# Issue order in a hybrid decoder layer: centred rows ahead of rotated keys, gating ahead of key sums, and a later wait for masked scores

## The diff under test

VectorE makes the centred rows before the rotated keys, and the addition to the state after the square sums and the decayed values. GpSimd makes the second norm's power first, then the query sums, the gating, and the key sums. The third block of gate weights is scaled after the mixing loop, between `silu` items 5, 6 and 7, and no more in iteration 16. The first gate product is issued before the wait for the last masked scores; the up product stays behind it.

```diff
@@ GpSimd, mixing loop
             for i in range(2, NORD):
-                if i > 3:
-                    q_sum(i)
                 if i >= 4:
                     rsqrt2(i - 3)
                 if i > 3:
+                    q_sum(i)
+                if i > 2:
+                    gate_centred(i - 1)
+                if i > 3:
                     k_sum(i)
                 if i > 2:
-                    gate_centred(i - 1)
                     gn_rsqrt(i - 1)
                     state_decay(i - 1)
@@ TensorE, gate_up(k)
                 if k == 0:
                     w.wait_ge("dve_s0t", 8)
-                    w.wait_ge("dve_pt", 2 * last)
...
                 ins.then_inc(S["pe_gate"], 1)
+                if k == 0:
+                    w.wait_ge("dve_pt", 2 * last)
                 for kc in range(8):
                     ins = e.matmul(PB[bu][:, :c1 - c0], lhsT=GU[:, f % 3, kc, 128:256],
@@ ScalarE, mixing loop and after
-                if i in (12, 14, 16):
+                if i in (12, 14):
                     scale_gu((i - 12) // 2, 0, 8)
...
             silu(5)
             scale2(last)
-            for k in range(6, NGU):
+            scale_gu(2, 0, 4)
+            silu(6)
+            scale_gu(2, 4, 8)
+            for k in range(7, NGU):
                 silu(k)
@@ VectorE, mixing loop
                 if i > 2:
                     head_sums(i - 1)
+                    centre(i - 1)
                 if i > 3:
                     rope_k(i)
                 if i > 2:
-                    centre(i - 1)
+                    square_sums(i - 1)
+                    decayed_values(i)
                     state_add(i - 1)
-                    decayed_values(i)
-                    square_sums(i - 1)
                     normed_rows(i - 1)
```

## What the kernel has to compute

```python
def _layer(x, ...):                      # x (N, L, 1024); 2048 prompt rows + 16 meta rows per core, 64 sample rows
    z = rmsnorm(x) @ w_in
    b_gate, c_gate, h, q, k, v, g = split(z)          # 512 columns each
    conv_out = b_gate * causal_conv3(c_gate * h)
    # retention, 8 heads of 64, chunks of 128 rows
    q, k = rope(q), rope(k) / 8
    intra = (q @ k.T * decay) @ v ; cross = (q * q_decay) @ S
    S = gamma_L * S + (k * k_decay).T @ v
    o = intra + cross
    o = (o - mean(o)) * rsqrt(var(o) + GN_EPS) * ret_norm_g      # per head
    x = x + concat(conv_out, silu(g) * o) @ w_out
    xn = rmsnorm(x)
    return x + (silu(xn @ w_gate) * (xn @ w_up)) @ w_down        # D_FF 2816
```

## Where the time went without the edit

| | |
|---|---|
| median of 3 runs (813.63 to 814.2) | 814.14 us |
| profiled execution, and its span on core 7 | 814.5 us, 812.6 us |
| spans of the other cores | 809.3 to 810.7 us |
| busy: TensorE, VectorE, ScalarE, GpSimd | 96%, 43%, 38%, 24% |
| 160:260, 100 us: TensorE, VectorE, GpSimd busy | 100.00, 77.23, 73.30 us |
| 140:160: TensorE busy, granted clock | 17.31 of 20 us, 0.91 |
| 320:340: TensorE busy, granted clock | 18.59 of 20 us, 1.00 |
| decayed values (L1293); state add (L1380, L1381) | 0.69 us; 0.40 + 0.42 us |
| gating (L658); power of the group norm (L650) | 1.27 us; 1.65 us |
| eight scalings of one gate block (L1146) | 3.29 us |

### One profiled run, no edit

The page is one execution under the profiler, slowest core; times in us unless marked ns, Lnnn a source line. Parts: engine busy times, 40 slices in busy tenths (PEclk is TensorE's granted clock), DMA queues, the critical chain, the costliest instruction groups (busy, mean ns, idle before and its releaser), DMA issues.

```text
span 812.6 us, 14018 instructions; the slowest of 8 cores (809.3 to 812.6 us)
## 1 busy us (share of the span) xinstructions
PE 783.9 (96%) x4948; PEld 422.2 (52%) x4948; DVE 352.3 (43%) x575; ACT 311.5 (38%) x630; POOL 197.0 (24%) x240
## 2 busy tenths in 40 slices
PE   3999999899999999999999999999999999999996
PEld 2786454455555454555555555555555544444444
DVE  4687667787787686422222222222222213322222
ACT  3487222455555566424344343434434111111111
POOL 5015116877865645200000101000000000000000
PEclk9999999999999999999999999999999999999999
DMA  8885957245656443155253342513120023233311
GB/s 176 164 253 127 190 88 134 72 148 143 166 136 136 123 127 79 53 166 101 52 93 64 68 88 53 104 27 53 27 42 11 3 79 105 113 121 105 121 59 65
DMA packets 38612, 81.95 MB, mean 101 GB/s; under 512 B 17088, under 2 KB 18880, under 8 KB 37776
## 3 DMA queue, kind: packets, MB, share of 16 engines
q1 hardware_dynamic: 29920, 53.12, 21.4%
q0 software_dynamic: 8400, 27.79, 20.3%
q10 hardware_dynamic: 224, 0.15, 0.1%
HBM read 85.70 MB, written 19.60 MB: 130 GB/s over the span
## 4 chain that ended last, share of the span: by engine, by line
PE 85%; issue 3%; DMA 3%; DVE 3%; ACT 2%; POOL 2%; DVEq 0%; SPq 0%; POOLq 0%; ACTq 0%
PE pb L1009 19%; PE pb L1013 19%; PE pb L1054 19%; PE pb L763 11%; PE pb L754 6%; PE pb L875 6%; DMA sb_X<-xp 2%; DMA sb_wd<-cwb 1%; POOL sb_gst L650 1%; PE pb L746 1%; ACT sb_gu L1146 1%; PE pb L1065 1%; PE pb L865 1%; DVE sb_ht L1347 1%; DVE sb_ht L1350 1%
## 5 line engine op out<-in xcount | busy, mean ns | idle before, releaser
L1009 PE MATMUL pb<-sb_xt,sb_gu 128*128 128x422 bf16 (+1 forms) x880 | 175.5, 342 | 1.4 <-DVE sb_wd L1415 1.4
L1013 PE MATMUL pb<-sb_xt,sb_gu 128*128 128x422 bf16 (+1 forms) x880 | 175.5, 342 | 0.0
L1486 DVE TENSOR_TENSOR sb_ht<-pb,sb_sgate 128x422 bf16<-128x422 f32 (+1 forms) x110 | 65.9, 599 | 248.5 <-PE pb L1013 243.9
L1054 PE MATMUL pb<-sb_wd,sb_ht 128*128 128x512 bf16 x704 | 152.1, 379 | 0.0
L1209 ACT ACTIVATE sb_sgate<-pb 128x422 f32<-128x422 f32 (+1 forms) x110 | 57.5, 523 | 181.9 <-PE pb L1009 181.9
L1009 PEld LDWEIGHTS pb<-sb_xt,sb_gu 128*128 128x128 bf16 x880 | 85.3, 97 | 73.0 <-issue 1.6
L1013 PEld LDWEIGHTS pb<-sb_xt,sb_gu 128*128 128x128 bf16 x880 | 85.4, 97 | 72.2
L763 PE MATMUL pb<-sb_ht,sb_xt 128*128 128x512 bf16 (+1 forms) x528 | 121.7, 383 | 0.7 <-DVE sb_X L1408 0.4
L1054 PEld LDWEIGHTS pb<-sb_wd,sb_ht 128*128 128x128 bf16 x704 | 68.9, 98 | 83.0
L754 PE MATMUL pb<-sb_xt,sb_wd 128*128 128x512 bf16 (+3 forms) x672 | 90.7, 294 | 2.3 <-DVE sb_xt L1261 2.3
L763 PEld LDWEIGHTS pb<-sb_ht,sb_xt 128*128 128x128 bf16 (+1 forms) x528 | 50.3, 99 | 56.4 <-issue 3.4
(11 more groups left out here) (133 smaller groups left out, 710.0 us busy)
## 6 DMA issues: line engine op xcount, KB each, us to landing
sb_X<-xp SPq DMA_DIRECT2D x32, 512.0 KB, 4.7
yp<-sb_X SPq DMA_DIRECT2D x32, 512.0 KB, 2.7
sb_gu<-gub POOLq DMA_DIRECT2D x22, 512.0 KB, 6.2
sb_X<-yp SPq DMA_DIRECT2D x16, 512.0 KB, 3.9
sb_wd<-wdb POOLq DMA_DIRECT2D x11, 512.0 KB, 8.2
sb_ht<-wretb POOLq DMA_DIRECT2D x4, 1024.0 KB, 23.7
sb_wd<-cwb POOLq DMA_DIRECT2D x12, 256.0 KB, 9.1
sb_wd<-srT SPq DMA_DIRECT2D x8, 256.0 KB, 3.0
```

The costliest lines, as they stand in the source:

```text
L1009: ins = e.matmul(PB[bg][:, :c1 - c0], lhsT=GU[:, f % 3, kc, 0:128], rhs=XT[:, kc, c0:c1], start=(kc == 0), stop=(kc == 7))
L1013: ins = e.matmul(PB[bu][:, :c1 - c0], lhsT=GU[:, f % 3, kc, 128:256], rhs=XT[:, kc, c0:c1], start=(kc == 0), stop=(kc == 7))
L1054: ins = e.matmul(PB[bk][:n, :], lhsT=HT[:, f, mcol(t):mcol(t) + n], rhs=WD[:, f, cb * 512:(cb + 1) * 512], start=(f == 0), stop=(f == NFF ...
L1486: e.tensor_tensor(out=HT[:, f, c0:c1], in0=PB[gu_banks(k)[1]][:, :c1 - c0], in1=sgate[:, k % 2, :c1 - c0], op=ALU.mult).then_inc(S["dve_ht ...
```

## Measured

Slower: a run takes 0.82% more time than it did.

The changed kernel takes 820.83 us, the median of 4 runs: 819.91, 819.97, 821.69 and 843.98 us. In the last of them one die ran at a lower clock, and it is left out of the ratio. The kernel before took 813.88 us in the runs beside it: ratio 1.0082, 95% interval 1.0062 to 1.0102. It is slower; 811.7 us was predicted.

A forecast was written before the change was run, and what follows sets the result against it. TensorE, busy 96% of the span, was taken to bound the kernel. The terms -1.4 - 1.0 + 0.8 - 0.3 - 0.5 summed to -2.4 us, so 811.7 us, range 809.3 to 814.2.

The forecast's parts named there:

- The first gate product: After the mixing loop: moving TensorE's wait for the last masked scores behind this product gains the whole 1.4 us.
- The shorter chain in the mixing loop: Mixing loop: chain to normed rows some 1 us earlier; TensorE wins 0.1 to 0.3 us in about six iterations, 1 us.
- The late state add: Iterations with eight scalings: state add behind square sums and decayed values delays scores, 0.4 us lost twice, 0.8 us.
- The strongest way to be slower: Late state add delays scores in all 15 iterations, 0.4 us each, 6 us against gains of 3.2: 817 us.
- The first full iteration: TensorE's 1.70 us wait before transposes of normed rows: square sums perhaps 0.25 us earlier, counted as a 0.3 us gain.
- a chance of full clock behind it: First full iteration: one chance in three that the slow matmuls behind the wait (1.6 us) go too, counted 0.5 us.

## Looking back

### Why the prediction was wrong

**The main cause.** GpSimd serves its program in order, and the change put the second norm's power at the head of each iteration, ahead of query sums, gating and key sums. The power needs a row square of ScalarE, and in the two iterations that follow eight scalings of gate weights (3.30 us) it comes late: in the first of them it ends at 266.3 us, some 2.2 us after the query sums could have started (264.1). The key sums then end at 270.8 us instead of 268.2 in the kernel before, and TensorE stands 2.07 us before the transposes of keys, twice. With GpSimd's old order alone put back the kernel took 815.76 us beside 815.21 of the kernel before (ratio 1.0005), where the whole change has ratio 1.0082. With the new order kept and seven of the eight scalings left out instead (which changes the outputs), it took 813.99 us (0.9982). Either end of the chain undone removes the loss.

The Trainium skill, Perfetto Trace Analysis, under "Tensor Engine Instruction", calls ScalarE's, VectorE's and GpSimd's queues strict FIFO. The trace agrees: GpSimd is idle for 7.69 us in front of the power, while the query sums behind it have their inputs for the last 2.4 us.

**The cost of a wait is more than its length.** On the slowest core the two iterations take 3.92 and 3.98 us more than the 12.16 us of their neighbours. About 2.3 us of each is the wait and the late start behind it, and the rest is TensorE at a lower clock: the granted clock reads 0.54 and 0.60 from 272 to 276 us, where 0.50 is the 1.2 GHz level, and eight matmuls take 2.61, 2.55 or 3.52 us instead of 1.89. The first part comes on every core; the second came behind eleven of the sixteen waits. Behind the other five eight matmuls took their usual 1.89 us and the iteration 14.5 us, so 1.6 us is what the clock added where it fell. The metric is the slowest core, and it had both falls.

**The first gate product.** The prediction took the wait of 1.4 us for the masked scores of the last tile as gone, mainly because it now stands behind the first gate product, and it was gone: the product starts 0.22 us behind the transposes of normed rows, where it was 1.79 us, a gain of 1.57 us. The reason was mostly another. The last masked scores ended at 329.43 us, ahead of the product at 329.46, so even at its old place the wait would have cost about 0.1 us. They started 1.09 us ahead of the transposes, where they had started 0.37 us behind. With GpSimd's old order put back they started 0.14 us behind again, and there the moved wait does the work: the product started at 325.02 us, 1.2 us before the scores ended. By these rows GpSimd's order or the moved wait alone is nearly enough, and the two gains don't add; no kernel with the wait at its old place was run.

**The shorter chain in the mixing loop.** The prediction said that the chain to the normed rows comes about 1 us earlier and that TensorE has 0.1 to 0.3 us of it to win in about six iterations, 1 us. In iterations 5 to 12 there was nothing to win: they last the same before and after. With most scalings left out, iterations 13 to 17 sum to 60.78 us against 61.74, the 0.96 us that were counted; but what had lengthened them in the kernel before may be the scalings themselves, and those are gone in that kernel too, so no run shows how much of it is the order's. In the whole change 0.56 us of it came, in iterations 14, 16 and 17. The step that failed is that one chain was taken for every iteration. The power ahead of the query sums was booked as a gain only; that it must wait for ScalarE's square, late behind the scalings, was not set against the key sums that TensorE needs. In the kernel before the power started just as late, at 266.41 us, so that trace had the price: 266.41 + 0.57 + 3 x 1.26 = 270.8 us for the end of the key sums, against transposes of keys at 268.46. The sum had no term for this, and it measured 3.85 and 3.67 us against the same two iterations before.

**The late state add.** The prediction booked 0.4 us in two iterations, 0.8 us, for scores that wait until the addition to the state has emptied their bank. With GpSimd's old order put back this is there: TensorE waits 0.37 us in each, and the iterations take 12.74 us against 12.16, 0.58 us more. In the whole change no such wait is left in them, as the transposes of keys ahead of the scores come later still. The strongest way to be slower was named as this state add in every iteration, 817 us. The kernel did become slower, but by another mechanism: with the state add put ahead of the square sums it stays at ratio 1.0070.

**The first full iteration.** For iteration 3, where TensorE waits for VectorE's normed rows, the prediction counted a gain of 0.3 us from earlier square sums, and 0.5 us for a chance of full clock behind it. Iteration 3 became 0.96 us longer and 4 by 0.14 us, and the matmuls behind the wait stayed slow (2.63 us for eight, where 1.89 is usual). The square sums started 0.15 us earlier from the iteration's start, the group norm's power behind them only 0.04 us (2.94 us against 2.98), as the gating ahead of it on GpSimd ended no earlier. And VectorE's normed rows took 1.90 us instead of 0.89, on all eight cores. Behind this wait six of eight cores had kept an iteration 4 of 12.8 us before; after, seven of eight had 14.0 to 14.5 us. With VectorE's old order put back the normed rows take 0.89 us and iteration 3 takes 5.93 us. Neither the state add's place nor that of the decayed values changes it alone.

### What to carry to other kernels

Before an operation is moved to the head of an engine's program, find what releases it in the worst iteration, not in a typical one, and add up all that will stand behind it. Occasional work on another engine, such as weights prepared every second iteration, is where that worst case lies. And take reorders on two engines as a pair: here GpSimd's without VectorE's took 834.79 us, 20 us more than the kernel before (one execution). Where the metric is the slowest core, look at a wait on all of them: what comes behind it can differ from core to core.

### What had not been expected of the hardware

The length of an idle stretch did not decide whether it cost clock. TensorE kept the granted clock 1.00 behind 0.97 us and behind 1.41 us of idle time, and on the slowest cores fell to 0.54 behind 2.07 us and to 0.53 behind 1.70 us. But in the same execution of the whole change, behind the same wait of 2.06 or 2.07 us at the same place of the program, eight matmuls took 1.89 us on some cores and up to 3.58 us on others: five waits without a fall, eleven with one. With VectorE's old order put back it was thirteen without and three with. What sets a core on one side or the other is not shown.

The normed rows of 1.90 us are the second. The timelines of iteration 3, before and then after, have the state decay (L636), VectorE's normed rows and GpSimd's sample decay (L672):

```profile
146.31 0.61 POOL L636 TENSOR_TENSOR sb_wd<-sb_wd,sb_tabs 128x256 f32<-128x256 f32 x1
146.58 0.89 DVE L1396 TENSOR_TENSOR sb_wd<-sb_wd,sb_gst 128x512 bf16<-128x512 f32 x1 [2.04 <-POOL sb_gst L650]
146.88 1.49 POOL L672 TENSOR_TENSOR sb_wd<-sb_wd,sb_tabs 128x512 f32<-128x512 f32 x1
```

```profile
145.29 0.60 POOL L636 TENSOR_TENSOR sb_wd<-sb_wd,sb_tabs 128x256 f32<-128x256 f32 x1
145.55 1.90 DVE L1401 TENSOR_TENSOR sb_wd<-sb_wd,sb_gst 128x512 bf16<-128x512 f32 x1 [0.79 <-POOL sb_gst L650]
145.86 1.03 POOL L672 TENSOR_TENSOR sb_wd<-sb_wd,sb_tabs 128x512 f32<-128x512 f32 x1
```

The starts have the same distances within 0.01 us, but before it is GpSimd's operation that is long, and after it is VectorE's: 1.90 us is about what is left of the state decay (0.34), the whole sample decay (1.0) and some 0.56 of its own. The Trainium skill, SBUF — State Buffer, under "SBUF: two separate sides", says that of a VectorE operation with two SBUF inputs and a GpSimd operation that reads SBUF, the one that starts first gets a shared pair of ports for the whole instruction, and the other is blocked. The rows agree in that each operation is long where it runs into the other's. By their start times alone they don't settle the order: after, the normed rows start 0.31 us ahead of the sample decay and yet end 0.56 us behind it. What decides is not settled by any run here. In iteration 3 VectorE's old order gave 0.89 us in two kernels and its new order 1.90 us in six; in the next iterations of those six, with distances of 0.27 to 0.30 us, the normed rows took 0.89 us.
